# A hybrid decoder step on one core: rows of w_u fetched three steps ahead, a last tile on 128 partitions, and sample attention moved beside the first expert choice

## The chip, the cores and the metric

One core of one Trainium2 chip runs the whole program. The metric is device time in microseconds (us), the median of several runs; smaller is better.

## What is computed

One layer for 1040 prompt positions (16 meta tokens and 1024 tokens) and 32 sample tokens (8 sequences of 4), all in float32:

```
h = rmsnorm(x) @ w_in -> q | k | v | p           # 4 heads, QK-norm, partial rotary
a = softmax(q1 k1) - lam * softmax(q2 k2)        # differential attention; the sample reads a paged cache
x = x + concat(rmsnorm(a v), pool_mix(p)) @ w_out
xb = rmsnorm(x)
q = xb @ w_query;  s = q . sub_keys              # 8 heads x 2 halves x 128 keys
top 16 of each half -> 256 sums -> top 16        # 128 experts of 16384 for each token
a = gelu(sum_d xb * w_u[eidx]) * softmax(top)
x = x + sum_k a_k * w_v[eidx_k]
```

Each of the 1072 tokens reads 128 rows of w_u and 128 rows of w_v, 4 KB each.

## The kernel before

**Tiles and stages.** The tokens lie in nine tiles of 128 rows. The last one (number 8) has 48 rows in use: 16 prompt tokens and the 32 sample tokens. A head stage (`head`) makes q, k, v and the pooled branch of all tiles. Then `fold` multiplies w_query with the sub-keys (16 folds) into `w_route`. From there on two programs run beside each other in every engine, written out by hand, step by step:

- `a_part(k, t)`, steps k = 0 to 127, makes the attention of tile t, the output projection, the routing scores and the choice of experts. The class `Plan` says at which k each piece stands: head h (h = 0 to 3) has its scores at 1+9h to 4+9h, VectorE's scaling at 5+9h and 6+9h, ScalarE's exponentials at 6+9h and 7+9h, TensorE's flips at 11+9h and on; `project` is 49 to 64, the residual x1 is formed at 65, `route` is 68 to 99, ScalarE takes the scores at 76, 84, 92 and 100, and the choice (`top_part`, 40 pieces on VectorE) is spread over k = 77 to 119; at `promote` = 122 the first 64 indices are handed on.
- `g_step(t, k)` works expert number k of tile t. GpSimd fetches 128 rows of w_u and 128 rows of w_v with two indirect DMAs (L540, L546) into slot `SLOT[k]` of a ring of five (four in `big`, one called `slot`). VectorE forms the dot products (L1415), ScalarE does the GELU (L987), the gate (L999) and a diagonal matrix (L1003), and TensorE adds diag @ row into `Y` (L819), four instructions for a step.

In the main loop each engine does `g_step(t, k)` and then `a_part(k, t + 1)`. All engines work strictly in the order of their program, so a wait inside `a_part` holds up the `g_step`s behind it.

**The ring.** The u half of a slot is given back (`u_free`) by ScalarE after the GELU of that step; the v half (`v_free`) by TensorE after its multiply. GpSimd's program is one loop that alternates u of step k and v of step k - 1, with a wait for the free half before each.

```
    if k < steps:  wait u_free[SLOT[k]];    fetch w_u rows of step k
    if k > 0:      wait v_free[SLOT[k-1]];  fetch w_v rows of step k-1
```

**The turn of a tile.** `promote(t)` on VectorE waits until the last w_v rows of the tile before have landed, since it overwrites the indices, copies them, and forms the new `h2c`; then come the first dot product, and `finish`, which copies `Y` out.

**The last tile.** Its 48 rows use only 48 lanes, so the 128 experts are folded onto two groups of lanes: experts 0 to 63 on lanes 0 to 47, experts 64 to 127 on lanes 64 to 111 (`FOLD` = 64, `ROWSF` = 112). It has 64 steps, on 112 partitions. Lanes 48 to 63 carry rows of the padding.

**The first tile.** Before the loop, `a_part(k, 0)` runs alone, the first 48 steps of it in threes behind each fold. Beside it for t = 0 stands the attention of the sample tokens over the cache (`sample`, `sample_scores` L708 and L710, `sample_values` L734), two groups of 20 steps from `sample0` = 55 on. It borrows the slots 2 to 4 of the ring, `diag`, `h2c` and the accumulator `Y`, and gives them back in `sample_out` at k = 95. `promote_lo` at k = 122 lets GpSimd start.

Of the kernel before, what the change touches and what calls it, by code (L numbers as in the profile page):

```python
# [32 lines left out]
P = 128  # L33
D = 1024
# [14 lines left out]
TILES = 9  # L49
# [30 lines left out]
KVBUF = 3  # L80
EARLY = 1
# [11 lines left out]
class Plan:  # L93
# [17 lines left out]
    sample0, samplew = project + 6, 20  # L111
# [32 lines left out]
def build(nc, x, xT, g1T, w_in, gqk, cs, mt, mst, state, w_pool, b_poolT, scaleT, wqT, skT, g2T, g2b, lams,  # L144
          rows01, w_out, subT, mask, mext, msam, ktc, vc, pages, wu, wv, iota,
          y_all, k_all, v_all, p_last, state_old):
    with ExitStack() as ctx:
# [199 lines left out]
        idx_lo, idx_hi = sem("idx_lo"), sem("idx_hi")  # L347
# [148 lines left out]
        def _(pool):  # L496
# [34 lines left out]
            def gather(r, steps):  # L531
                for k in range(steps + 1):
                    if k == 0:
                        pool.wait_ge(idx_lo, n(idx_lo))
                    if k == PICKS // 2 and k < steps:
                        pool.wait_ge(idx_hi, n(idx_hi))
                    if k < steps:
                        s = SLOT[k]
                        pool.wait_ge(u_free[s], n(u_free[s]))
                        pool.indirect_dma_start(ring[s][0:r, 0:D], None, wu,  # L540
                                                bass.IndirectOffsetOnAxis(ap=idx_c[0:r, k:k + 1], axis=0)
                                                ).then_inc(u_landed[s], 16)
                    if k > 0:
                        s = SLOT[k - 1]
                        pool.wait_ge(v_free[s], n(v_free[s]))
                        pool.indirect_dma_start(ring[s][0:r, D:2 * D], None, wv,  # L546
                                                bass.IndirectOffsetOnAxis(ap=idx_c[0:r, k - 1:k], axis=0)
                                                ).then_inc(v_landed[s], 16)

            for t in range(LAST):  # L550
                gather(P, PICKS)
            gather(ROWSF, PICKS // 2)
# [3 lines left out]
        def _(pe):  # L556
# [254 lines left out]
            def g_step(t, k, r, steps):  # L811
                s = SLOT[k]
                w = P if r == P else ROWS8
# [26 lines left out]
            for k in range(PICKS // 2):  # L840
                g_step(LAST, k, ROWSF, PICKS // 2)
# [3 lines left out]
        def _(act):  # L845
# [136 lines left out]
            def g_step(t, k, r):  # L982

                s = SLOT[k]
                w = P if r == P else ROWS8
                act.wait_ge(dot_ready, n(dot_ready))
                act.activation(gel[0:r, s:s + 1], dots[0:r, s:s + 1], ACT.Gelu).then_inc(act_own, 1)  # L987
                act.wait_ge(act_own, n(act_own))
                act.sem_inc(u_free[s], 1)
                if k == 0:  # L990
# [4 lines left out]
                    if r < P:  # L995
# [3 lines left out]
                act.activation(amp[0:r, s:s + 1], gel[0:r, s:s + 1], ACT.Copy, scale=gate_c[0:r, k:k + 1])\  # L999
# [3 lines left out]
                act.activation(diag[0:r, s * P:s * P + w], (ident if r == P else fold_id)[0:r, 0:w], ACT.Copy,  # L1003
                               scale=amp[0:r, s:s + 1]).then_inc(diag_ready, 1)
# [7 lines left out]
            for k in range(PICKS // 2):  # L1012
                g_step(LAST, k, ROWSF)
# [3 lines left out]
        def _(dve):  # L1017
# [393 lines left out]
            def g_step(t, k, r):  # L1411
# [56 lines left out]
            for k in range(EARLY, PICKS // 2):  # L1468
                g_step(LAST, k, ROWSF)
# [126 lines left out]
```

## Time and profile before

| what | value |
|---|---|
| median of 3 runs | 3684.67 us (3673.29 to 3687.18) |
| the profiled execution, its own time | 3701.57 us |
| its span, first to last instruction | 3699.4 us |
| busy TensorE, VectorE, ScalarE, GpSimd | 3073.5, 2195.3, 1423.3, 2357.1 us |
| mean granted clock of TensorE | 0.954 |
| bytes moved | 1207.86 MB, 1132.60 MB of them by GpSimd's queue |

PE is TensorE's matmul, PEld its weight load, DVE is VectorE, ACT ScalarE, POOL GpSimd, SP SyncE. Times are microseconds from the start of the span. Busy time does not contain the time that an engine needs to get from one instruction to the next; in the rows of a timeline the number in brackets is the idle time ahead of an instruction, with what ended it. "issue" means that nothing visible was waited for. For a DMA issued by POOL, the row shows the time POOL spent on it, not the transfer.

### The profile page before, as it was taken

The numbers are of one execution on the slowest core, as the hardware profiler recorded it, in microseconds if no ns is written. First come the engines' busy times: TensorE is split into PE (matmuls) and PEld (weight loads), VectorE is DVE, ScalarE is ACT, GpSimd is POOL, SyncE is SP. The second block draws the span as 40 slices with busy tenths as digits, with TensorE's granted clock in tenths as the row PEclk, the third lists the DMA queues.
The fourth block names the chain that finished last, engine by engine and source line by source line (L and its number), as shares of the span: only waits on it lengthen the run. The fifth ranks groups of instructions, "written<-read, shape, count | busy, mean of one in ns | idle before, by whom it ended". The sixth has DMA issues, their size and how long they took to land.

```text
span 3699.4 us, 32092 instructions
## 1 busy us (share of the span) xinstructions
PE 3073.5 (83%) x7658; PEld 1315.0 (36%) x7658; DVE 2195.3 (59%) x5097; ACT 1423.3 (38%) x3900; POOL 2357.1 (64%) x2195
## 2 busy tenths in 40 slices
PE   7998856997899789878987898889888987898665
PEld 3445632342334233333333333334333333333111
DVE  2223264578558754965596559556955694559433
ACT  1121105433643454345335533553355334533222
POOL 0000007777777777777777777777777776677764
PEclk9999868999999999999999999999999999999988
DMA  5224209999999999999999999999999998899999
GB/s 200 74 85 170 81 20 359 407 377 376 406 397 381 393 399 394 372 397 359 377 385 378 373 371 378 373 377 382 384 371 364 382 374 317 323 371 385 284 239 223
DMA packets 340417, 1207.86 MB, mean 326 GB/s; under 512 B 39640, under 2 KB 40024, under 8 KB 340104
## 3 DMA queue, kind: packets, MB, share of 16 engines
q0 software_dynamic: 311296, 1132.60, 82.6%
q1 hardware_dynamic: 28944, 73.30, 5.6%
q8 instruction: 62, 1.02, 0.1%
q14 instruction: 115, 0.94, 0.1%
HBM read 1191.89 MB, written 14.04 MB: 326 GB/s over the span
## 4 chain that ended last, share of the span: by engine, by line
POOL 34%; PE 28%; issue 12%; DVE 11%; DMA 8%; ACT 6%; DVEq 0%; SPq 0%; ACTq 0%; PEldq 0%; POOLq 0%
POOL big L546 14%; POOL big L540 14%; PE Y L819 12%; DMA big<-in_wv,idx_c 5%; POOL slot L540 3%; DVE big L1415 3%; POOL slot L546 3%; PE Y L576 3%; PE S L576 3%; PE S L752 2%; ACT L987 2%; PE S L644 2%; PE S L772 1%; DVE qpw L1252 1%; DMA big<-in_wu,idx_c 1%
## 5 line engine op out<-in xcount | busy, mean ns | idle before, releaser
L819 PE MATMUL Y<-big,diag 128*128 128x512 f32 (+1 forms) x3540 | 1769.1, 627 | 474.0 <-DMA big<-in_wv,idx_c 237.6
L1415 DVE CUSTOM_DVE_ANT_0 big<-big,h2c 128x1024 f32<-128x1024 f32 (+1 forms) x885 | 1081.8, 1229 | 680.0 <-DMA big<-in_wu,idx_c 651.0
L540 POOL DMA_INDIRECT big<-in_wu,idx_c x885 | 940.2, 1062 | 613.7 <-DVEq L1393 289.7
L819 PEld LDWEIGHTS Y<-big,diag 128*128 128x128 f32 (+1 forms) x3540 | 632.0, 191 | 1484.5 <-issue 962.2
L546 POOL DMA_INDIRECT big<-in_wv,idx_c x885 | 960.2, 1085 | 307.4 <-issue 255.4
L987 ACT ACTIVATE gel<-dots 128x1 f32<-128x1 f32 (+1 forms) x1088 | 219.2, 201 | 1374.2 <-DVE dots L1415 1322.7
L819 PE MATMUL Y<-slot,diag 128*128 128x512 f32 (+1 forms) x812 | 406.8, 625 | 84.2 <-ACT diag L1003 42.8
L1003 ACT ACTIVATE diag<-ident,amp 128x128 f32<-128x128 f32 x1024 | 411.2, 402 | 34.4
L999 ACT ACTIVATE amp<-gel,gate_c 128x1 f32<-128x1 f32 (+1 forms) x1088 | 320.6, 295 | 130.6 <-ACT gel L987 3.6
L1415 DVE CUSTOM_DVE_ANT_0 slot<-slot,h2c 128x1024 f32<-128x1024 f32 (+1 forms) x203 | 249.6, 1230 | 178.1 <-DMA slot<-in_wu,idx_c 171.2
L772 PE MATMUL S<-big,work 128*128 128x512 f32 x576 | 297.2, 604 | 0.0
L540 POOL DMA_INDIRECT slot<-in_wu,idx_c x203 | 222.9, 1098 | 83.9 <-issue 59.8
L546 POOL DMA_INDIRECT slot<-in_wv,idx_c x203 | 214.0, 1054 | 71.8 <-issue 58.2
L819 PEld LDWEIGHTS Y<-slot,diag 128*128 128x128 f32 (+1 forms) x812 | 143.8, 191 | 303.8 <-issue 194.5
L519 POOL TENSOR_TENSOR big<-big 128x1024 f32<-128x1024 f32 x9 | 18.1, 2014 | 245.4 <-DMA big<-in_xT 245.4
L772 PEld LDWEIGHTS S<-big,work 128*128 128x128 f32 x576 | 109.9, 193 | 134.5 <-issue 133.9
L1249 DVE MAX8 qpw<-work 128x8 f32<-128x128 f32 (+1 forms) x432 | 126.7, 327 | 37.7 <-ACTq L975 31.3
L1252 DVE FIND_INDEX8 qpw<-qpw,work 128x8 uint32<-128x128 f32 (+1 forms) x432 | 138.0, 330 | 0.0
L987 ACT ACT_TABLE_LOAD x89 | 114.2, 1283 | 9.2 <-DVE dots L1415 5.2
L576 PE MATMUL Y<-big 128*128 128x512 f32 x256 | 113.2, 601 | 4.7 <-issue 4.7
L1142 DVE CUSTOM_DVE_ANT_0 work<-S,maskw 128x1024 f32<-128x1024 f32 (+7 forms) x72 | 58.2, 808 | 93.7 <-ACTq L933 42.7
L576 PE MATMUL S<-big 128*128 128x512 f32 x256 | 111.2, 592 | 0.0
(179 smaller groups left out, 2111.9 us busy)
## 6 DMA issues: line engine op xcount, KB each, us to landing
big<-in_wu,idx_c POOLq DMA_INDIRECT x885, 6.5
big<-in_wv,idx_c POOLq DMA_INDIRECT x885, 6.5
big<-in_w_in SPq DMA_DIRECT2D x8, 1024.0 KB, 11.2
big<-in_wqT SPq DMA_DIRECT2D x4, 2048.0 KB, 7.7
big<-in_xT SPq DMA_DIRECT2D x9, 512.0 KB, 3.7
big<-in_x SPq DMA_DIRECT2D x9, 512.0 KB, 4.6
big<-in_mt SPq DMA_DIRECT2D x9, 512.0 KB, 5.1
qp_dram<-big SPq DMA_DIRECT2D x9, 512.0 KB
```

Source lines behind the costliest of these rows:

```text
L540: pool.indirect_dma_start(ring[s][0:r, 0:D], None, wu, bass.IndirectOffsetOnAxis(ap=idx_c[0:r, k:k + 1], axis=0)).then_inc(u_landed[s], 16)
L546: pool.indirect_dma_start(ring[s][0:r, D:2 * D], None, wv, bass.IndirectOffsetOnAxis(ap=idx_c[0:r, k - 1:k], axis=0)).then_inc(v_landed[s] ...
L576: mm = pe.matmul(zbank[q], hxT[par][:, c * P:(c + 1) * P], w_in_sb[:, q, c, :], start=(c == 0), stop=(c == DC - 1))
L644: mm = pe.matmul(bank_of(c, t)[:, lo:hi], qT[r, h, :], KT3[r, h, lo:hi], start=True, stop=True)
L772: mm = pe.matmul(route_bank[q], aT[:, c * P:(c + 1) * P], w_route[:, c, q * 512:(q + 1) * 512], start=(c == 0), stop=(c == DC - 1), skip_g ...
L819: mm = pe.matmul(Y[0:w, m * 512:(m + 1) * 512], diag[0:r, s * P:s * P + w], ring[s][0:r, D + m * 512:D + (m + 1) * 512], start=(k == 0), s ...
L987: act.activation(gel[0:r, s:s + 1], dots[0:r, s:s + 1], ACT.Gelu).then_inc(act_own, 1)
L999: act.activation(amp[0:r, s:s + 1], gel[0:r, s:s + 1], ACT.Copy, scale=gate_c[0:r, k:k + 1])\
L1003: act.activation(diag[0:r, s * P:s * P + w], (ident if r == P else fold_id)[0:r, 0:w], ACT.Copy, scale=amp[0:r, s:s + 1]).then_inc(diag_re ...
L1249: dve.max(values[:, g, lo:lo + 8], source[:, g, :]).then_inc(dve_own, 1)
L1252: dve.max_index(indices[:, g, lo:lo + 8], values[:, g, lo:lo + 8], source[:, g, :])\
L1415: dot = dve.tensor_tensor_reduce(out=ring[s][0:r, 0:D], in0=ring[s][0:r, 0:D], in1=h2c[0:r, :], scale=1.0, scalar=0.0, op0=ALU.mult, op1=A ...
```

## The change

The loop over GpSimd's fetches issues w_u of step k beside w_v of step k - `LEAD`, with `LEAD` = 3, and runs on across the tiles, so that the first three w_u fetches of a tile stand ahead of the last three w_v fetches of the tile before. `promote` waits for the last three w_v steps instead of the last one. The last tile's steps work on all 128 partitions instead of 112, with the same 48 columns of output. The sample attention starts at `take[0] + 2` = 78 and its `sample_out` is at 118. The first 32 indices of the first tile are handed to GpSimd when the first quarter of the choice is done (`idx_lo`, k = 86), 32 more at k = 122 (`idx_mid`). For tile 0 all folds stand ahead of all steps of `a_part`, and `scale_w_out` is at `norm` = 47.

```diff
+LEAD = 3
-    sample0, samplew = project + 6, 20
+    sample0, samplew = take[0] + 2, 20
...
-            def gather(r, steps):
-                for k in range(steps + 1):
-                    if k == 0:
-                        pool.wait_ge(idx_lo, n(idx_lo))
-                    if k == PICKS // 2 and k < steps:
-                        pool.wait_ge(idx_hi, n(idx_hi))
-                    if k < steps:
...
-                    if k > 0:
...
-            for t in range(LAST):
-                gather(P, PICKS)
-            gather(ROWSF, PICKS // 2)
+            def gather_u(t, k):
+                s = SLOT[k]
+                if k == 0:
+                    pool.wait_ge(idx_lo, n(idx_lo))
+                if t == 0 and k == 2 * TOPK:
+                    pool.wait_ge(idx_mid, n(idx_mid))
+                if t < LAST and k == PICKS // 2:
+                    pool.wait_ge(idx_hi, n(idx_hi))
+                pool.wait_ge(u_free[s], n(u_free[s]))
+                pool.indirect_dma_start(ring[s][:, 0:D], None, wu,
...
+            def gather_v(k):
+                s = SLOT[k]
+                pool.wait_ge(v_free[s], n(v_free[s]))
+                pool.indirect_dma_start(ring[s][:, D:2 * D], None, wv,
...
+            steps = [(t, k) for t in range(TILES) for k in range(PICKS if t < LAST else PICKS // 2)]
+            for i in range(len(steps) + LEAD):
+                if i < len(steps):
+                    gather_u(*steps[i])
+                if i >= LEAD:
+                    gather_v(steps[i - LEAD][1])
...
-                    mm = pe.matmul(Y[0:w, m * 512:(m + 1) * 512], diag[0:r, s * P:s * P + w],
-                                   ring[s][0:r, D + m * 512:D + (m + 1) * 512],
+                    mm = pe.matmul(Y[0:w, m * 512:(m + 1) * 512], diag[:, s * P:s * P + w],
+                                   ring[s][:, D + m * 512:D + (m + 1) * 512],
...
             for j in range(GROUPS):
                 fold(j)
-                for k in range(3 * j, 3 * j + 3):
-                    a_part(k, 0)
-            for k in range(3 * GROUPS, PICKS):
+            for k in range(PICKS):
                 a_part(k, 0)
...
             def promote(t, last=False):
 
                 if t > 0:
-                    s = SLOT[PICKS - 1]
-                    dve.wait_ge(v_landed[s], t * 16 * SLOT.count(s))
+
+                    for k in range(PICKS - LEAD, PICKS):
+                        dve.wait_ge(v_landed[SLOT[k]], (t - 1) * 16 * SLOT.count(SLOT[k]) + 16 * USE[k])
...
             for j in range(GROUPS):
                 fold(j)
-                for k in range(3 * j, 3 * j + 3):
-                    a_part(k, 0)
-            scale_w_out()
-            for k in range(3 * GROUPS, PICKS):
+            for k in range(PICKS):
                 a_part(k, 0)
+                if k == Plan.norm:
+                    scale_w_out()
+                if (0, TOPU - 1) in Plan.choice(k):
+
+                    dve.tensor_copy(idx_c[:, 0:2 * TOPK], idx_n[:, 0:2 * TOPK]).then_inc(dve_own, 1)
+                    dve.wait_ge(dve_own, n(dve_own))
+                    dve.sem_inc(idx_lo, 1)
```

**Where the fetches move.** GpSimd's queue at the start of the fetches, before (L540 is w_u, L546 is w_v; the number behind `u_free` or `v_free` is the slot):

```order
L540 DMA big<-in_wu,idx_c 128x1024 [waits pool_own,u_free0,idx_lo]
L540 DMA big<-in_wu,idx_c 128x1024 [waits u_free1]
L546 DMA big<-in_wv,idx_c 128x1024 [waits v_free0]
L540 DMA big<-in_wu,idx_c 128x1024 [waits u_free2]
L546 DMA big<-in_wv,idx_c 128x1024 [waits v_free1]
L540 DMA big<-in_wu,idx_c 128x1024 [waits u_free3]
L546 DMA big<-in_wv,idx_c 128x1024 [waits v_free2]
L540 DMA slot<-in_wu,idx_c 128x1024 [waits u_free4]
```

The same place in the changed kernel (L541 is w_u, L548 is w_v):

```order
L541 DMA big<-in_wu,idx_c 128x1024 [waits pool_own,u_free0,idx_lo]
L541 DMA big<-in_wu,idx_c 128x1024 [waits u_free1]
L541 DMA big<-in_wu,idx_c 128x1024 [waits u_free2]
L541 DMA big<-in_wu,idx_c 128x1024 [waits u_free3]
L548 DMA big<-in_wv,idx_c 128x1024 [waits v_free0]
L541 DMA slot<-in_wu,idx_c 128x1024 [waits u_free4]
L548 DMA big<-in_wv,idx_c 128x1024 [waits v_free1]
L541 DMA big<-in_wu,idx_c 128x1024 [waits u_free0]
L548 DMA big<-in_wv,idx_c 128x1024 [waits v_free2]
```

A fetch of w_v now stands behind a fetch of w_u that is three steps further on, and behind its wait for a free u half.

**Where the choice and the sample meet.** VectorE in the first tile, changed kernel, from the residual x1 (L1355) on; the pieces of the choice are L1249 to L1258, the sample's are L1187, L1188 and L1195:

```order
L1355 TENSOR_TENSOR work<-work,S 128x1024 [waits dve_own,proj_ready,x1_in]
L1362 RECIPROCAL sm<-sm 128x1 [waits dve_own,rs2_ready]
L1249 MAX qpw<-work 128x8 [waits dve_own,sc_ready]
L1249 MAX qpw<-work 128x8
L1252 MAX_INDEX qpw<-qpw,work 128x8 [waits dve_own]
L1252 MAX_INDEX qpw<-qpw,work 128x8
L1258 MATCH_REPLACE work<-qpw,work 128x128 [waits dve_own]
L1258 MATCH_REPLACE work<-qpw,work 128x128
L1187 MEMSET diag 128x640 [waits sam_in,dve_own]
L1188 MEMSET slot 128x1664
L1195 COPY diag<-big 64x4x4 [waits dve_own]
L1195 COPY diag<-big 64x4x4
```

Before, the sample's pieces L1187 to L1195 stood ahead of L1355, and the second half of the choice had none of the sample's work between its pieces.

## Rows read from the trace of the kernel before

**Rows 1.** The page: the chain that ended last, by engine.
```profile
POOL 34%; PE 28%; issue 12%; DVE 11%; DMA 8%; ACT 6%; DVEq 0%; SPq 0%; ACTq 0%; PEldq 0%; POOLq 0%
```
**Rows 2.** Windows, tiles 1 to 7 of the g steps and tile 8.
```profile
core 0: us, PE busy (x) PEld busy (x) DVE busy (x) ACT busy (x) POOL busy (x), PEclk, DMA share, GB/s
918.00:1265.00 347.00, 299.53 (x680) 121.82 (x679) 235.41 (x551) 156.91 (x440) 265.11 (x257) 0.98 1.01 393
...
2697.00:3062.00 365.00, 316.47 (x754) 132.97 (x753) 244.63 (x551) 163.84 (x444) 272.65 (x257) 0.97 0.98 373
3062.00:3452.00 390.00, 324.73 (x784) 135.70 (x782) 249.30 (x588) 167.19 (x464) 273.87 (x257) 0.97 0.93 348
3452.00:3690.00 238.00, 145.29 (x253) 29.26 (x252) 80.02 (x129) 52.97 (x191) 142.90 (x123) 0.87 1.03 244
```
**Rows 3.** Timeline of the last tile, POOL (start, duration, idle before).
```profile
3473.58 1.65 POOL L546 DMA_INDIRECT slot<-in_wv,idx_c  x1 [0.90 <-PE Y L819]
3475.53 0.92 POOL L540 DMA_INDIRECT big<-in_wu,idx_c  x1 [0.30 <-issue]
```
**Rows 4.** Timeline of the last tile, VectorE.
```profile
3473.21 1.23 DVE L1415 CUSTOM_DVE_ANT_0 big<-big,h2c 112x1024 f32<-112x1024 f32 x1 [2.54 <-DMA big<-in_wu,idx_c]
```
**Rows 5.** Windows of 20 us, the fastest stretch of the loop.
```profile
3060.00:3080.00 20.00, 17.35 (x38) 5.86 (x36) 10.07 (x15) 5.75 (x20) 15.45 (x15) 0.99 1.03 411
```
**Rows 6.** DMA of the last tile (3500 to 3600) and of tile 6's end (3000 to 3050).
```profile
big<-in_wv,idx_c POOLq DMA_INDIRECT x22, 16.7
...
big<-in_wu,idx_c POOLq DMA_INDIRECT x15, 6.2
```
**Rows 7.** Timeline at x1 of tile 3 (beside g steps of tile 2).
```profile
1430.19 0.94 POOL L546 DMA_INDIRECT big<-in_wv,idx_c  x1 [0.30 <-issue]
...
1440.17 1.22 DVE L1355 TENSOR_TENSOR work<-work,S 128x1024 f32<-128x1024 f32 x1 [3.41 <-PE S L752]
1448.03 0.20 ACT L987 ACTIVATE gel<-dots 128x1 f32<-128x1 f32 x1
1448.55 1.73 POOL L540 DMA_INDIRECT slot<-in_wu,idx_c  x1 [2.28 <-ACTq L989]
1450.59 0.93 POOL L546 DMA_INDIRECT big<-in_wv,idx_c  x1 [0.30 <-issue]
```
**Rows 8.** Timeline at the turn from tile 1 to tile 2.
```profile
1256.21 1.67 POOL L546 DMA_INDIRECT slot<-in_wv,idx_c  x1 [0.30 <-issue]
...
1266.41 0.20 ACT L987 ACTIVATE gel<-dots 128x1 f32<-128x1 f32 x1 [3.27 <-DVE dots L1415]
1270.13 0.93 POOL L540 DMA_INDIRECT big<-in_wu,idx_c  x1 [0.30 <-issue]
```
**Rows 9.** DMA issues of 555 to 560, the first fetches.
```profile
big<-in_wu,idx_c POOLq DMA_INDIRECT x2, 5.5
```
**Rows 10.** DMA issues of 2500 to 2600: median us to landing.
```profile
big<-in_wv,idx_c POOLq DMA_INDIRECT x29, 6.6
```
**Rows 11.** Groups by form, 325 to 386: TensorE's matmuls of the folds, a head's flip.
```profile
L629 PE MATMUL Y<-work,big 128*128 128x128 f32 x128 | 20.5, 329 | 5.3 <-DVEq L1098 5.3
L629 PE MATMUL S<-work,big 128*128 128x128 f32 x128 | 18.8, 309 | 0.0
...
L672 PE MATMUL T<-ident,work 128*128 128x128 f32 x4 | 1.6, 402 | 9.1 <-DVEq L1179 9.1
```
**Rows 12.** Timeline, TensorE's first `project`.
```profile
388.97 3.78 PE L752 MATMUL S<-big,work 128*128 128x512 f32 x4 [1.59 <-DVEq L1130]
```
**Rows 13.** Groups by form, 385 to 512: TensorE's matmuls of the sample and of `project`.
```profile
L734 PE MATMUL Y<-big,slot 128*128 128x128 f32 x128 | 28.5, 358 | 2.8 <-DVEq L1230 2.8
L708 PE MATMUL Y<-big,diag 128*128 128x128 f32 x128 | 20.9, 287 | 0.0
L734 PE MATMUL Y<-V,slot 48*128 48x128 f32 x64 | 19.4, 391 | 0.0
L710 PE MATMUL Y<-KT,diag 128*128 128x48 f32 x64 | 10.2, 242 | 0.0
...
L752 PE MATMUL S<-big,qpw 128*128 128x512 f32 x16 | 7.7, 605 | 0.0
```
**Rows 14.** Windows of the first tile's stages, 416 to 555.
```profile
416.00:454.00 38.00, 34.03 (x152) 23.47 (x151) 3.68 (x20) 6.32 (x10) 0.00 (x0) 0.87 0.23 68
454.00:512.00 58.00, 52.95 (x211) 35.17 (x210) 28.85 (x128) 2.55 (x6) 0.00 (x0) 0.79 0.15 46
512.00:555.00 43.00, 3.26 (x8) 1.14 (x6) 39.58 (x144) 0.69 (x1) 0.00 (x0) 0.57 0.02 6
```
**Rows 15.** Timeline at the start of the fetches: idx copy, first fetch, first GELU, eighth fetch.
```profile
555.33 0.20 DVE L1387 COPY idx_c<-idx_n 128x64 int32<-128x64 int32 x1
...
555.88 1.12 POOL L540 DMA_INDIRECT big<-in_wu,idx_c  x1 [289.67 <-DVEq L1393]
...
562.01 0.20 ACT L987 ACTIVATE gel<-dots 128x1 f32<-128x1 f32 x1 [5.12 <-DVE dots L1415]
...
567.04 1.34 POOL L540 DMA_INDIRECT slot<-in_wu,idx_c  x1 [0.30 <-issue]
```
**Rows 16.** Waits of tile 6, 2697 to 3062: who waited for whom, us, times, longest.
```profile
PE Y L819 <- ACT diag L1003: 35.2, 27, 3.0
```

More of the change, by code:

```diff
@@ L345, in build @@
         pt_ready = sem("pt_ready")
-        idx_lo, idx_hi = sem("idx_lo"), sem("idx_hi")
+        idx_lo, idx_mid, idx_hi = sem("idx_lo"), sem("idx_mid"), sem("idx_hi")
         u_free = [sem(f"u_free{s}") for s in range(SLOTS)]
@@ L809, in a_part, with g_step @@
                     route(k - at.route)
-            def g_step(t, k, r, steps):
+            def g_step(t, k, w, steps):
                 s = SLOT[k]
-                w = P if r == P else ROWS8
                 if k == 0:
@@ L840, in _ @@
             for k in range(PICKS // 2):
-                g_step(LAST, k, ROWSF, PICKS // 2)
+                g_step(LAST, k, ROWS8, PICKS // 2)
         @block.scalar
@@ L980, in a_part, with g_step @@
                     act.activation(gate_n[:, :], gate_n[:, :], ACT.Exp).then_inc(gexp_out, 1)
-            def g_step(t, k, r):
+            def g_step(t, k, w):
                 s = SLOT[k]
-                w = P if r == P else ROWS8
                 act.wait_ge(dot_ready, n(dot_ready))
-                act.activation(gel[0:r, s:s + 1], dots[0:r, s:s + 1], ACT.Gelu).then_inc(act_own, 1)
+                act.activation(gel[:, s:s + 1], dots[:, s:s + 1], ACT.Gelu).then_inc(act_own, 1)
                 act.wait_ge(act_own, n(act_own))
@@ L1002, in g_step @@
                 act.wait_ge(v_free[s], t * SLOT.count(s) + USE[k])
-                act.activation(diag[0:r, s * P:s * P + w], (ident if r == P else fold_id)[0:r, 0:w], ACT.Copy,
-                               scale=amp[0:r, s:s + 1]).then_inc(diag_ready, 1)
+                act.activation(diag[:, s * P:s * P + w], (ident if w == P else fold_id)[:, 0:w], ACT.Copy,
+                               scale=amp[:, s:s + 1]).then_inc(diag_ready, 1)
             for k in range(PICKS):
@@ L1012, in _ @@
             for k in range(PICKS // 2):
-                g_step(LAST, k, ROWSF)
+                g_step(LAST, k, ROWS8)
         @block.vector
@@ L1409, in promote, with g_step @@
                 dve.sem_inc(gate_ready, 1)
-            def g_step(t, k, r):
+            def g_step(t, k):
                 s = SLOT[k]
                 dve.wait_ge(u_landed[s], t * (16 * SLOT.count(s)) + 16 * USE[k])
-                dot = dve.tensor_tensor_reduce(out=ring[s][0:r, 0:D], in0=ring[s][0:r, 0:D], in1=h2c[0:r, :],
+                dot = dve.tensor_tensor_reduce(out=ring[s][:, 0:D], in0=ring[s][:, 0:D], in1=h2c[:, :],
                                                scale=1.0, scalar=0.0, op0=ALU.mult, op1=ALU.add,
-                                               accum_out=dots[0:r, s:s + 1])
+                                               accum_out=dots[:, s:s + 1])
                 if k < PICKS - 1:
@@ L1436, in g_rest @@
                 for k in range(EARLY, PICKS):
-                    g_step(t, k, P)
+                    g_step(t, k)
                     if k == Plan.x1n_free:
@@ L1448, in turn @@
                 for k in range(EARLY):
-                    g_step(t, k, ROWSF if last else P)
+                    g_step(t, k)
                 finish(P, SLOT[PICKS - 1])
@@ L1453, in _ @@
                 fold(j)
-                for k in range(3 * j, 3 * j + 3):
-                    a_part(k, 0)
-            scale_w_out()
-            for k in range(3 * GROUPS, PICKS):
+            for k in range(PICKS):
                 a_part(k, 0)
+                if k == Plan.norm:
[4 more added lines that the diff above has]
+                    dve.sem_inc(idx_lo, 1)
                 if k == Plan.promote:
-                    promote_lo()
+                    half = slice(2 * TOPK, PICKS // 2)
+                    dve.tensor_copy(idx_c[:, half], idx_n[:, half]).then_inc(dve_own, 1)
+                    dve.wait_ge(dve_own, n(dve_own))
+                    dve.sem_inc(idx_mid, 1)
             dve.wait_ge(sam_kept, n(sam_kept))
@@ L1463, in _ @@
             for k in range(EARLY):
-                g_step(0, k, P)
+                g_step(0, k)
             for t in range(LAST):
@@ L1468, in _ @@
             for k in range(EARLY, PICKS // 2):
[L1469 removed]
+                g_step(LAST, k)
             finish(ROWS8, SLOT[PICKS // 2 - 1])
```

18 lines of the change are left out of this document (6 added, 12 removed).

## Prediction

> **What bounds the kernel.** I read the page's chain first [rows 1]: POOL has its largest share, 34%, with another 12% of "issue". The windows of the loop say why [rows 2]. Tile 1 takes 347 us; POOL is busy 265.1 of them with 256 fetches (257 by the row), and ahead of each fetch stands a gap of 0.30 us with nothing waited for [rows 3]: 256 x 0.30 = 77, together 342 of 347. So in an ordinary tile the rate at which POOL writes out fetches is the pace, 347/128 = 2.71 us a step. A bare fetch costs POOL 0.92 us, one that begins inside VectorE's dot product 1.65 us: the one at 3473.58 ends at 3475.23, only after the dot of 3473.21 to 3474.44 [rows 3, 4]. Without such delays a step is 2 x (0.92 + 0.30) = 2.44 us; the fastest stretch, 411 GB/s [rows 5], is 1.0486 MB / 411 = 2.55 us. Tile 7 has the same POOL work, 273.9 + 77 = 351, in 390 us: 39 us are waits. The last tile is unlike the rest: 238 us for 64 steps, 3.72 each (3.76 in its middle), with POOL busy only 142.9, the DMA engines full (1.03) and 244 GB/s.
>
> The Trainium skill (Perfetto Trace Analysis, Roofline) puts a single core's ceiling at 16 DMA engines, about 435 GB/s. An estimate from it is 2.41 us a step; row 411 lies just under it, and the sum goes by 2.55 to 2.71.
>
> **The last tile.** Its step becomes an ordinary one, since the shape of fetch, dot and multiply is that of the other tiles. Nothing runs beside it, so I take 2.67 us, between 2.55 [rows 5] and 2.71 [rows 2]. The 16 more lanes bring 64 x 2 x 16 x 4 KB = 8.4 MB, already in that price. 64 x (3.76 - 2.67) = **-70 us**, bounds -58 (2.85, tile 6's 365/128 [rows 2]) and -77 (2.55). Fetches wait 16.7 us for their landing in the last tile, about 6.2 elsewhere [rows 6]; the queue that stands there is what should go.
>
> **LEAD = 3.** The fetches are as many as before, and each is issued by the same engine. What changes is how far POOL can run on while the GELUs stand still, since a w_v fetch now stands behind the w_u fetch three steps on, and that waits for the GELU five steps before it. The places are those where the data of the newest w_v is itself what the rest waits for. I found two per tile.
> - *x1* [rows 7]. TensorE's order is g step 64, the last `project`, so VectorE's x1 (L1355, 1440.17) waits for rows fetched at 1430.19; dots and GELUs 65 to 67 stand behind it. The GELU that frees the slot ends at 1448.23, and POOL had issued w_u through 71 and w_v through 70: it waited 2.28 us. From the fetch of w_v 64 to that of w_v 71 are 20.4 us, for 7 steps. With LEAD = 3 the fetch behind the same GELU is w_v 69: the same 20.4 us carry 5 steps. Two steps less, 2 x 2.67 = +5.3 us.
> - *The turn* [rows 8]. `promote` waits for w_v 127 (issued 1256.21) and the GELU of step 0 comes at 1266.41, done at 1266.61. Then w_u 5 (0.3 + 0.94) and w_v 2 at 1268.16. That is 11.95 us for three steps, which take 3 x 2.7 = 8.1 undisturbed: +3.85. Before, w_u 5 was issued at 1270.13, 3.5 us after its slot was free, so nothing was lost there.
>
> Each is 1.0 us less because the queue is empty after a pause and rows land in 5.5 instead of some 6.5 us [rows 9, 10]. Together (5.3 + 3.85 - 2.0) = 7.1 us a tile, x 8 = **+57 us**. Below: all of it may be hidden, and the rows of w_v now land later in relation to their u, when TensorE may need them less; of the 39 us of tile 7's waits part may even go: -66 in all (some 8 us a tile). Above: the same pause can arise at VectorE's wait for each head's exponentials; see the rivals.
>
> **The first tile.** Folds first: TensorE spends 39.3 us on them and waits 9.1 us for the heads' scaling [rows 11]. Cover and covered change places: the heads' pieces no longer have a fold behind which to wait, the folds run on without them. I take 0, bounds -9 and +9. Then `project`, from 389 on as now [rows 12]: 16 of its matmuls in a clean stretch take 7.7 us [rows 13], so 32 take 15.4, to 404; 31.1 us of the sample's scores no longer stand between. x1, its square root, flips: 5.5 us; 8 steps of `route` at 0.95 = 7.6; the choice starts at **418**. It needs VectorE for 28.85 + 39.58 = 68 us [rows 14], to 486. TensorE has behind 418 the other 24 steps of `route` (22.8) and the whole sample, 28.5 + 20.9 + 19.4 + 10.2 = 79.0 us [rows 13]: 418 + 101.8 = **520**. So TensorE is the later one now, and the sample's return of slots, `h2c` and `Y` at 520 sets the start. `promote` and the first dot and GELU take some 9.3 us from there, to 529.3: from 555.88 to the GELU's end at 562.21 they took 6.3 before [rows 15], and 3 more are my allowance for copying `Y` out. POOL has by then issued seven fetches, five w_u and two w_v, since the first 32 indices come early and the slots come back at 520; the eighth follows at 529.6. In the kernel before the eighth began at 567.04 [rows 15]. Gain **-37 us**. Bounds: -57, if the sample fills gaps in `route` and ends at 500, and -16, if the sample's own chain (ScalarE and VectorE between scores and values) leaves TensorE idle for 21 us, as VectorE's later steps can delay it; TensorE's clock was 0.79 in that stretch and 0.57 when it was idle [rows 14]. VectorE's queue holds the rest of the choice behind the sample's pieces, and ScalarE's exponentials stand behind the scores of both.
>
> SyncE's queue holds the same 208 instructions, and moving the sample's loads costs nothing while they have 100 us. `idx_mid` is a copy of 0.2 us [rows 15] and `promote`'s two more waits are for earlier fetches than the third: nothing.
>
> **Sum** against the profiled execution's own 3701.57: -37 - 70 + 57 = -50, 3651.6. The median of the runs lies 17 lower (3684.67), so the forecast is **3635 us**.
>
> **Rivals.**
> 1. *The lead costs nothing.* The waits that tiles 6 and 7 have at TensorE are for ScalarE's diagonal (35.2 us in tile 6 [rows 16]), not for data; a pause could be made up by POOL afterwards at 2.44 us a step against 2.71. Against it: POOL is busy or in its gap all the time. Then -37 - 70 = -107: **3578**; lower still if tile 7's waits shrink.
> 2. *The start's gain is lost*: the sample is stretched by its own chain and by the low clock. A sample that ends 27 us after 520 leaves -10 - 70 + 57 = -23: **3662**.
> 3. *Slower: the lead also pins at the heads.* In tiles 3 to 6 each of four heads holds ScalarE and VectorE for a softmax; if w_u of five steps on waits there as at x1, 16 more places of 5.3 us: +85. 57 + 85 - 107 = +35: **3720**. It decides from 13 us of lead cost a tile on (107/8). For: tile 6 already takes 365 instead of 347. Against: there no TensorE step that VectorE waits for is tied to the newest w_v.
> 4. *The padding is what is slow, and the change adds to it.* Lanes 48 to 63 all hold the same empty row and choose the same experts, so 16 lanes read one 4 KB row of w_u at once; with 128 lanes 32 do. If that makes the step 3.76 instead of 2.67 x 112/128 = 2.34, it costs 1.42 us, and twice as much is 2.67 + 2.84 = 5.5 us a step: 64 x (5.5 - 3.76) = +112. -37 + 57 + 112 = +132: **3817**. For: the DMA share is 1.03 with fewer bytes. Against: nothing else in the trace shows repeated rows to be slow, and only this tile has another shape, too.
>
> The Trainium skill (SBUF — State Buffer, Door 1: The DMA port swizzle) lets partitions 0 to 111 reach all 16 ports, and its fullest port serves 8 partitions in both shapes. By it 112 lanes would be no slower than 128, 2.67 us and not the 3.76 of the trace, which speaks for rival 4.
>
> **Chances.** Forecast 0.48, rival 1 0.23, rival 2 0.06, rival 3 0.11, rival 4 0.12. A measurement of this kernel tells about 0.5% (18 us) from no change. Faster is the forecast's case but for its edge, rival 1 and half of rival 2: 0.71. Same is 0.09. Slower, rival 4 and most of rival 3, 0.20. The range runs from 3560 (rival 1 with some waits of tile 7 gone) to 3720 (rival 3), and leaves out rival 4 and the end of rival 1.
>
> **What would show it.** In the changed profile: `sample_out` near 520 and the first w_v fetch near 522; the last tile at 2.67 us a step, about 390 GB/s, landing under 8 us; POOL's waits for ScalarE at w_u up by some 7 us a tile, at x1 and at the turn, with tile 1 at 354 us. Wrong would be: POOL without such waits (rival 1), waits at the heads (3), a last tile over 3.76 a step (4), or a first dot after 540 (2).

## The result and the profile after

| | before | changed |
|---|---|---|
| median of 4 runs | 3681.09 us | 3895.27 us (3888.63 to 3897.53) |
| ratio | | 1.0584, 95% interval 1.0542 to 1.0625 |
| profiled span | 3699.4 us | 3886.6 us |

The change makes the kernel 5.8% slower; 3635 us were forecast, in a range of 3560 to 3720. The windows of the changed kernel, for tiles 1, 6, 7 (cut at the first dot product of each tile) and 8, answer to [rows 2]:

```profile
core 0: us, PE busy (x) PEld busy (x) DVE busy (x) ACT busy (x) POOL busy (x), PEclk, DMA share, GB/s
923.50:1303.30 379.80, 307.96 (x677) 120.29 (x676) 235.86 (x550) 155.00 (x440) 279.96 (x256) 0.97 0.96 359
...
2883.00:3283.50 400.50, 325.75 (x753) 130.93 (x752) 243.63 (x550) 162.61 (x444) 279.53 (x256) 0.97 0.94 340
3283.50:3711.60 428.10, 341.80 (x781) 136.70 (x780) 249.10 (x589) 166.13 (x464) 276.42 (x256) 0.94 0.88 317
3711.60:3875.00 163.40, 119.25 (x244) 25.97 (x244) 79.66 (x128) 52.97 (x191) 122.51 (x121) 0.98 1.00 391
```

Tile 1 takes 380 us instead of 347, and tile 8 163 instead of 237. From the timeline of VectorE, between first dots: the eight tiles took 560.7 to 3452.7 = 2892 before and take 540.1 to 3711.6 = 3171.5 now. So the span's +187 is +280 in the eight tiles, -72 from the last tile's first dot to the end (-73 in its 64 steps) and -21 ahead of the first dot. These are the two profiled executions. The one of the kernel before took 3701.6 us, 20 more than its median, and the one of the changed kernel 3888.6, 7 less, so the medians lie 214 us apart; where the other 27 us stand no trace shows.

The waits of POOL, of the whole kernel (us in total, times, longest; each contains the usual 0.3 us), before:

```profile
POOL big L540 <- ACTq L989: 57.6, 32, 3.5
POOL big L546 <- PE Y L819: 51.3, 45, 2.6
POOL slot L540 <- ACTq L989: 24.1, 16, 3.3
POOL slot L546 <- PE Y L819: 13.5, 12, 2.6
```

and changed:

```profile
POOL big L541 <- ACTq L989: 265.1, 130, 8.2
POOL slot L541 <- ACTq L989: 45.2, 23, 4.0
POOL big L548 <- PE Y L823: 0.6, 2, 0.3
```

By these lines the w_u fetch now waits for a GELU 153 times instead of 48. Summed over tiles 0 to 7 of POOL's timeline, with 0.3 us taken off each gap, its waits grew from 79 to 300 us (+221), and the fetches themselves from 2192 to 2254 us (+62). Together +283, which is the tiles' +280. So POOL is still the pace, as [rows 1, 2] said; it is idle, and its fetches are longer.

**Where it waits.** In tile 1 the waits stand at w_u 5 (5.4 us), 54 (4.0), 71 and 72 (5.6), 82 (3.3), and under 1 us each at 6, 90, 98 and 106. The one at 54 shows what is going on (timeline of the changed kernel):

```profile
1068.12 0.60 PE L747 MATMUL T<-ident,maskw 128*128 128x128 f32 x4
1068.75 0.60 ACT L914 ACTIVATE work<-T 128x512 f32<-128x512 f32 x1 [6.51 <-PE T L747]
1069.54 0.20 ACT L987 ACTIVATE gel<-dots 128x1 f32<-128x1 f32 x1 [0.19 <-ACT work L914]
1070.05 0.94 POOL L541 DMA_INDIRECT big<-in_wu,idx_c  x1 [4.30 <-ACTq L989]
1070.50 0.19 ACT L987 ACTIVATE gel<-dots 128x1 f32<-128x1 f32 x1
...
1071.29 0.94 POOL L548 DMA_INDIRECT big<-in_wv,idx_c  x1 [0.30 <-issue]
1071.44 0.19 ACT L987 ACTIVATE gel<-dots 128x1 f32<-128x1 f32 x1
```

ScalarE, in its step 49, waited 6.51 us for a flip (a transpose by TensorE, L747, step 48), which in TensorE's order stands behind the multiply of step 48 and so behind rows of w_v that had only just landed. The GELU of step 50, whose dot had ended at 1063.71, stands behind ScalarE's wait. POOL needs that GELU for w_u 54, and w_v 51 stands behind w_u 54. From the issue of w_v 48 (1059.75) to that of w_u 54 (1070.05) are 10.3 us, in which POOL had only w_v 48 to 50 and w_u 52 and 53 to issue. That is the mechanism that the prediction describes at x1, but at a place that I had not looked at.

Put in general: where ScalarE or VectorE, in step k + 1, waits in `a_part` for TensorE's work of step k, the GELU of k + 2 stands behind that wait, and POOL needs it for w_u k + 7, five steps on. TensorE then has only the w_v that were issued ahead of w_u k + 7: with LEAD = 1 those up to step k + 5, five more than the one it works at (13.5 us at 2.7 us a step), with LEAD = 3 those up to k + 3, three more (some 8 us). In the rows above the chain from the issue of a w_v to the GELU that it holds up took 10 us: the first covers that, the second does not. The indices fit: x1 (step 65) gives w_u 71, the scores that ScalarE takes at 76, 84, 92 and 100 give w_u 82, 90, 98 and 106, the exponentials of head 0 at 6 and 7 give w_u 12 and 13. I call slots minus LEAD the **distance**, which is how far the w_v may run beyond the step in which ScalarE or VectorE stands: 4 before, 2 now.

At one place it is one less, in both kernels. Since 128 is no multiple of five, `SLOT` has two rounds of only four slots, steps 50 to 57, and w_u 54 to 61 follow the GELU of four steps before. That is why w_u 54 needs GELU 50 and not 49. Over the eight tiles w_u 54 alone waits 19 us in the changed kernel, at distance 1, and nothing before, at 3.

From tile 3 on the heads' places (w_u 12, 13, 21, 22, 30, 31, 39, 40, the GELUs just behind the exponentials of head 0 to 3) come on top: tile 3's waits are 35.8 us, tile 7's 75.1 (38.2 before). By place, summed over the eight tiles, before and changed:

| place | w_u | waits before | changed |
|---|---|---|---|
| the turn | 5 to 9 | 0 | 43 |
| the heads | 10 to 47 | 57 | 135 |
| flip ahead of `project` | 48 to 60 | 0 | 25 |
| x1 | 61 to 77 | 8 | 47 |
| the scores' takes | 78 to 127 | 8 | 47 |
| all w_v | | 5 | 2 |

### The profile page after: what moved, and what is told of

It is laid out like the page before. It is cut to its first block, busy times and chain, and to the rows that moved or that the text cites. A ratio compares the mean times of both kernels' runs of the same rounds, so it can differ in the third digit from the quotient of the medians.

```text
span 3886.6 us, 32101 instructions
## 1 busy us (share of the span) xinstructions
PE 3142.0 (81%) x7658; PEld 1303.2 (34%) x7658; DVE 2192.2 (56%) x5098; ACT 1409.5 (36%) x3898; POOL 2401.5 (62%) x2195
## 4 chain that ended last, share of the span: by engine, by line
POOL 32%; PE 27%; DMA 15%; issue 12%; ACT 7%; DVE 6%; ACTq 0%; DVEq 0%; SPq 0%; PEldq 0%; POOLq 0%
POOL big L541 14%; POOL big L548 13%; PE Y L823 11%; DMA big<-in_wv,idx_c 10%; DMA slot<-in_wv,idx_c 5%; POOL slot L541 3%; PE Y L581 3%; PE S L581 3%; PE S L777 2%; POOL slot L548 2%; ACT L987 2%; PE S L649 1%; DVE big L1416 1%; PE S L757 1%; PE Y L739 1%
## 5 line engine op out<-in xcount | busy, mean ns | idle before, releaser
L823 PE MATMUL Y<-big,diag 128*128 128x512 f32 (+1 forms) x3540 | 1796.5, 633 | 534.4 <-DMA big<-in_wv,idx_c 413.4
L541 POOL DMA_INDIRECT big<-in_wu,idx_c x885 | 948.3, 1072 | 781.6 <-ACTq L989 265.1
L1416 DVE CUSTOM_DVE_ANT_0 big<-big,h2c 128x1024 f32<-128x1024 f32 x885 | 1077.8, 1228 | 600.3 <-DMA big<-in_wu,idx_c 567.1
L548 POOL DMA_INDIRECT big<-in_wv,idx_c x885 | 988.8, 1117 | 269.9 <-issue 269.2
L823 PEld LDWEIGHTS Y<-big,diag 128*128 128x128 f32 (+1 forms) x3540 | 618.9, 191 | 1597.7 <-DMA big<-in_wv,idx_c 964.1
L987 ACT ACTIVATE gel<-dots 128x1 f32<-128x1 f32 x1088 | 217.4, 200 | 1254.2 <-DVE dots L1416 1204.9
L823 PE MATMUL Y<-slot,diag 128*128 128x512 f32 (+1 forms) x812 | 416.3, 637 | 131.8 <-DMA slot<-in_wv,idx_c 108.8
L999 ACT ACTIVATE amp<-gel,gate_c 128x1 f32<-128x1 f32 x1088 | 320.6, 295 | 130.5 <-ACT gel L987 3.6
L1416 DVE CUSTOM_DVE_ANT_0 slot<-slot,h2c 128x1024 f32<-128x1024 f32 x203 | 249.5, 1229 | 136.6 <-DMA slot<-in_wu,idx_c 128.9
L541 POOL DMA_INDIRECT slot<-in_wu,idx_c x203 | 222.0, 1094 | 111.7 <-issue 66.5
L548 POOL DMA_INDIRECT slot<-in_wv,idx_c x203 | 223.3, 1100 | 61.9 <-issue 61.9
L1142 DVE CUSTOM_DVE_ANT_0 work<-S,maskw 128x1024 f32<-128x1024 f32 (+7 forms) x72 | 58.3, 809 | 246.0 <-ACTq L934 126.9
L914 ACT ACTIVATE work<-T 128x512 f32<-128x512 f32 (+3 forms) x83 | 44.3, 533 | 350.2 <-PE T L677 289.0
L1249 DVE MAX8 qpw<-work 128x8 f32<-128x128 f32 (+1 forms) x432 | 126.7, 327 | 74.8 <-ACTq L976 66.2
```

The source lines that it names most:

```text
L541: pool.indirect_dma_start(ring[s][:, 0:D], None, wu, bass.IndirectOffsetOnAxis(ap=idx_c[:, k:k + 1], axis=0)).then_inc(u_landed[s], 16)
L548: pool.indirect_dma_start(ring[s][:, D:2 * D], None, wv, bass.IndirectOffsetOnAxis(ap=idx_c[:, k:k + 1], axis=0)).then_inc(v_landed[s], 16)
L823: mm = pe.matmul(Y[0:w, m * 512:(m + 1) * 512], diag[:, s * P:s * P + w], ring[s][:, D + m * 512:D + (m + 1) * 512], start=(k == 0), stop= ...
L987: act.activation(gel[:, s:s + 1], dots[:, s:s + 1], ACT.Gelu).then_inc(act_own, 1)
L999: act.activation(amp[:, s:s + 1], gel[:, s:s + 1], ACT.Copy, scale=gate_c[:, k:k + 1])\
L1142: dve.tensor_tensor_reduce(out=exp_of(c, t), in0=bank_of(c, t), in1=mask_sb[:, 0:keys_of(t)], scale=-(QK ** -0.5), scalar=3e38, op0=ALU.ad ...
```

## Experiments

**Undoing the lead, and the distance by two roads.** In the changed kernel:

```diff
-LEAD = 3
+LEAD = 1        # a_lead1; 2 in a_lead2
```
```diff
-SLOT = [s for i in range(_LONG + _SHORT) for s in range(SLOTS - 1 if 10 <= i < 10 + _SHORT else SLOTS)]
+SLOT = [k % 4 for k in range(PICKS)]        # a_lead1_ring4 (LEAD = 1), a_lead2_ring4 (LEAD = 2)
```

> The changed kernel with LEAD = 1; everything else as changed. Theory 1 (distance: a pause of the GELUs costs what the newest w_v can no longer cover, and that is slots minus lead, 5 - 1 = 4 steps here) and theory 2 (w_v simply lands late behind three w_u, whatever the ring) both expect the whole loss of the tiles (279 us) to go: first tile -21, last tile -74, so 3681 - 95 = 3586 us, POOL's waits for ScalarE back from 310 to under 85 us. If LEAD is not the cause (theory 3: 128 lanes, new start or changed waits in promote slow the tiles), it stays near 3890.

> The changed kernel with LEAD = 2, distance 5 - 2 = 3. Each wait of POOL at a w_u fetch (5, 54, 71, 82, 106, and the heads' 12, 21, 30, 39) should shrink by one step, 2.7 us, and those under 2.7 vanish: of 310 us about a third is left, 3586 + 90 = 3675 us (3640 to 3710). Theory 2, late w_v in proportion to the lead: half of 300, 3735 us.

> LEAD = 1 with a ring of four slots (SLOT[k] = k mod 4), distance 4 - 1 = 3, as with LEAD = 2 and five slots. Theory 1: as a_lead2, within 25 us of it (3675). Theory 2: as a_lead1, w_v is no later than there: 3586 to 3610.

> LEAD = 2 with four slots, distance 2, as in the changed kernel with LEAD = 3 and five. Theory 1: as the changed kernel, 3895 within 30 us. Theory 2: as a_lead2 (3675 to 3735).

Then, in a second group, LEAD = 0 in the changed kernel, and LEAD = 3 alone in the kernel before (the changed loop over the fetches, with 112 rows in the last tile, and the three waits in `promote`):

```diff
-LEAD = 3
+LEAD = 0        # a_lead0
-                    for k in range(PICKS - LEAD, PICKS):
+                    for k in range(PICKS - 1, PICKS):
```
```diff
-            for t in range(LAST):
-                gather(P, PICKS)
-            gather(ROWSF, PICKS // 2)
...
+            for i in range(len(steps) + LEAD):        # b_lead3, LEAD = 3
+                if i < len(steps):
+                    gather_u(*steps[i])
+                if i >= LEAD:
+                    gather_v(*steps[i - LEAD])
```

> The changed kernel with w_v of a step right behind its own w_u, distance 5. Theory 1: one more step of cover at every place; with LEAD = 1 POOL still waits 78 us for ScalarE, 38 of them in tile 7; some 2/3 of it should go, 3603 - 50 = 3553 us; at least no loss. Rival: w_v now waits for TensorE's multiply five steps before (no such wait is left with LEAD = 1), and holds up w_u behind it: over 3620 us.

> The kernel before with LEAD = 3 alone (its first tile, its last tile on 112 partitions). Theory 1: distance 5 - 3 = 2 costs what it costs in the changed kernel, 8 tiles x 35 us = 279, and the last tile stays at 3.76 us a step: 3681 + 279 = 3960 us (within 30). If the new start or the 128 lanes had a part in the tiles' loss: under 3900.

Measured (waits of POOL in tiles 0 to 7 at w_u / at w_v, in us, without the 0.3; the profile puts 63 of the 74 us at w_u before and 260 of the 298 in the changed kernel down to ScalarE, the rest to "issue"):

| kernel | slots, LEAD | distance | median us | ratio to before (interval) | tiles 0 to 7 | waits |
|---|---|---|---|---|---|---|
| a_lead0 | 5, 0 | 5 | 3631.5 | 0.9868 (0.9830 to 0.9905) | 2924 | 13 / 87 |
| before | 5, 1 | 4 | 3681.1 | 1 | 2892 | 74 / 5 |
| a_lead1 | 5, 1 | 4 | 3602.8 | 0.9818 (0.9779 to 0.9856) | 2889 | 76 / 6 |
| a_lead2 | 5, 2 | 3 | 3693.1 | 1.0066 (1.0037 to 1.0095) | 2973 | 125 / 2 |
| a_lead1_ring4 | 4, 1 | 3 | 3684.9 | 1.0041 (1.0012 to 1.0069) | 2958 | 126 / 10 |
| a_lead2_ring4 | 4, 2 | 2 | 3849.3 | 1.0501 (1.0458 to 1.0544) | 3126 | 260 / 3 |
| changed | 5, 3 | 2 | 3895.3 | 1.0584 (1.0542 to 1.0625) | 3172 | 298 / 2 |
| b_lead3 | 5, 3 | 2 | 3984.1 | 1.0819 (1.0772 to 1.0866) | 3179 | 288 / 2 |

LEAD = 1 takes all of the tiles' loss away. Its 3603 us are 17 above the 3586 that I expected, because I took 95 us off the median of before, and they were a difference to its profiled execution, which lies 20 us above that median; the two profiles differ by 96. b_lead3 has the whole loss, with nothing else of the change: the lead alone is to blame. The ring of four slots separates the theories. If w_v's late place in the queue were what costs, a_lead1_ring4 would have stayed at 3586 to 3610 us; it costs as much as a_lead2, 3685 against 3693, with the same 126 and 125 us of waits at w_u. At distance 2 the two roads lie 46 us apart, more than the 30 I allowed: the distance gives most of the price. Of the rest (260 against 298 us of waits) 17 us stand at w_u 54, which waits 2.5 us in all in a_lead2_ring4, whose ring has four slots everywhere, and 19 in the changed kernel, whose distance is 1 there. What is left over I did not separate. In the eight tiles the price is 69 to 84 us from distance 4 to 3, and another 168 to 198 from 3 to 2: it grows faster than the steps taken, since places with slack left show no wait until it is gone.

LEAD = 0 is where theory 1 missed: 3631, not 3553, nor even "no loss" against LEAD = 1; the rival that I had named beside it (over 3620) came true. The waits at w_u did shrink, to 13 us, but the w_v fetch now waits for TensorE:

```profile
POOL big L548 <- PE Y L823: 88.2, 61, 4.0
POOL slot L548 <- PE Y L823: 19.8, 14, 2.9
```

Its slot's v half is free only after the multiply of five steps before, and a w_u that is free stands behind it. So of the four values tried LEAD = 1 is best, between two waits.

**One place taken away.** If waits stand where VectorE or ScalarE wait for the newest multiply, then moving one such place must remove its waits and leave the others. In the changed kernel (LEAD = 3):

```diff
-    x1 = project + 2 * DC
+    x1 = project + 2 * DC + 3
```

> The changed kernel, LEAD = 3, with x1 and all that stands behind it (route, choice, promote) three steps later on every engine, while project stays. Theory 1: x1 no longer waits for the multiply of the newest rows, so the waits of POOL at w_u 71 and 72 (5.1 to 6.8 us a tile) go and do not come back elsewhere: 3895 - 45 = 3850 us. Rival: the distance of 2 only moves the pause to the next place of the chain (flips, route): 3885 to 3900.

3837.87 us, ratio 1.0451 (1.0410 to 1.0492), 57 us less than the changed kernel. The timeline at x1 of tile 1, changed:

```profile
1114.33 0.93 POOL L548 DMA_INDIRECT slot<-in_wv,idx_c  x1 [0.30 <-issue]
1119.05 1.40 POOL L541 DMA_INDIRECT big<-in_wu,idx_c  x1 [3.79 <-ACTq L989]
...
1115.67 1.22 DVE L1355 TENSOR_TENSOR work<-work,S 128x1024 f32<-128x1024 f32 x1 [8.66 <-PE S L757]
```

and in a_x1late:

```profile
1109.36 1.22 DVE L1355 TENSOR_TENSOR work<-work,S 128x1024 f32<-128x1024 f32 x1 [0.68 <-PE S L757]
1109.79 0.94 POOL L548 DMA_INDIRECT big<-in_wv,idx_c  x1 [0.30 <-issue]
...
1111.03 1.96 POOL L541 DMA_INDIRECT slot<-in_wu,idx_c  x1 [0.30 <-issue]
...
1113.29 1.32 POOL L548 DMA_INDIRECT big<-in_wv,idx_c  x1 [0.30 <-issue]
```

VectorE's wait fell from 8.66 to 0.68 us, and POOL has no wait at w_u 71 and 72 in any tile; over the eight tiles its waits fell from 298 to 255. The pause did not move on to the route. But the other places did not stay quite as they were: of the 46 us that went at x1 19 came back at the turn and the heads, while 15 more went at w_u 54 and behind x1. The fetches took 14 us less, which with the 42 us of waits is, to 1 us, what the eight tiles gained (55).

**The last tile.** Two kernels from the one before, b_fetch128 and b_distinct:

```diff
-            gather(ROWSF, PICKS // 2)
+            gather(P, PICKS // 2)
```
```diff
-                dve.tensor_copy(idx_c[:, half], idx_n[:, half]).then_inc(dve_own, 1)
+                dve.tensor_copy(idx_c[0:ROWS8 if last else P, half], idx_n[0:ROWS8 if last else P, half]).then_inc(dve_own, 1)
```

> The kernel before, in whose last tile only the fetches are on 128 partitions; dot, GELU and multiply stay on 112. Shape theory (a fetch of 112 rows is slow, one of 128 not): last tile 163 to 170 us instead of 237, 3681 - 70 = 3611 us. If the engines' work on 112 partitions had made the difference: 3681 or more.

> The kernel before, last tile on 112 partitions, but lanes 48 to 63 keep the indices of tile 7, so that no two of them ask for the same row. Shape theory: the last tile stays at 3.76 us a step, 3681 us. Repeated-row theory (my rival 4, which the changed kernel's 2.56 us with twice the repeated lanes already speaks against): 2.3 to 2.7 us a step, 3681 - 70 = 3611 us.

b_fetch128: 3622.50 us, ratio 0.9850 (0.9812 to 0.9889). b_distinct: 3667.27 us, ratio 0.9980 (0.9950 to 1.0010). The windows of the last tile, b_fetch128 first, then b_distinct:

```profile
3448.40:3611.80 163.40, 119.50 (x251) 26.12 (x252) 78.81 (x127) 52.97 (x191) 122.92 (x123) 1.00 1.02 406
```
```profile
3441.90:3650.70 208.80, 124.17 (x251) 26.63 (x252) 78.91 (x127) 52.98 (x191) 140.85 (x121) 0.98 1.03 278
```

Fetching 128 rows instead of 112 is the whole gain: 406 GB/s for 244, while dot, GELU and multiply stay on 112. By the traces the 112 rows without the repeated ones take 209 us instead of 237, so the shape costs 208.8 - 163.4 = 45 us and the 16 lanes that ask for one row another 28. The medians of the same session (3679.3 for the kernel before) confirm the shape and leave the repeated rows open: b_distinct lies 45 us above b_fetch128, but only 12 below the kernel before, with an interval of -4 to 18 us, which contains 0 and not 28. What speaks for an effect is the mean step of the last tile, 3.76 us in both traces with the repeated rows on 112 lanes (before and b_lead3) and 3.31 in b_distinct. Why 112 rows are slow no run shows. With 128 rows 32 such lanes cost nothing that shows: the tile runs at the rate of the fastest stretch in [rows 5].

**The start.** With LEAD = 1, the sample at two other places:

```diff
-    sample0, samplew = take[0] + 2, 20
+    sample0, samplew = route, 20        # a_lead1_s68; project + 6 in a_lead1_s55
```

> LEAD = 1, and the sample where it was before the change (project + 6 = 55); folds first, the early 32 indices and 128 lanes stay. If the move of the sample brings most of the start's gain: first GELU at 550 to 555, 3603 + 11 = 3614 us. If folds first and the early indices bring it: 541 to 545, 3603.

> LEAD = 1, and the sample starts with route (68) instead of two steps behind the first take (78). The trace of the changed kernel shows the sample's second values alone on TensorE from 495 to 527 at 7.6 us for a group that took 4.2 at full clock. With route beside them TensorE should not fall idle before: first GELU at 527 instead of 541.6, 3603 - 14 = 3589 us. If the choice's later start (about 430 for 415) counts in full: 3603 or a little more.

a_lead1_s55: 3613.99 us, first GELU at 559.9; a_lead1_s68: 3607.38 us, at 540.3; a_lead1 itself has its first dot at 542.2 (559.9 and 540.3 belong to dots at 558.7 and 539.0). In the medians the three (0.9822, 0.9812 and 0.9818 of before) can't be told apart; the traces can: the sample's move brings 16.5 us of the 18.5 by which the first dot of a_lead1 is earlier than 560.7, folds first and the early indices some 2. In a_lead1_s68 the slots come back 15 us earlier than in the changed kernel, and POOL then waits 18 us for the first GELU, because VectorE's choice ends no sooner:

```profile
520.36 0.94 POOL L541 DMA_INDIRECT slot<-in_wu,idx_c  x1 [0.31 <-issue]
521.61 0.94 POOL L548 DMA_INDIRECT big<-in_wv,idx_c  x1 [0.30 <-issue]
540.76 1.40 POOL L541 DMA_INDIRECT big<-in_wu,idx_c  x1 [18.21 <-ACTq L989]
```

There TensorE is done with the sample's values at 510.7, but VectorE's last piece of the choice ends at 534.7 (535.4 in the changed kernel). VectorE is now the later one, so a still earlier sample should gain nothing; I did not run one.

**The fastest version.** LEAD = 1 with the later x1, in the changed kernel:

```diff
-LEAD = 3
+LEAD = 1
-    x1 = project + 2 * DC
+    x1 = project + 2 * DC + 3
```

> The changed kernel with LEAD = 1 and with x1 and all behind it three steps later, a candidate for the fastest version. Theory 1: at distance 4 the place at x1 costs only 0.7 to 2.1 us a tile (w_u 72), so at most 8 us go: 3595 to 3603 us. If the later x1 itself helped a_x1late by more than its wait (57 us where 45 were expected), 3590 or less.

3584.26 us, ratio 0.9723 (0.9677 to 0.9768), the fastest of all kernels run. POOL's waits in the eight tiles are 73 us against a_lead1's 81, and its fetches took 2177 us against 2191. So the second expectation (3590 or less) came true, but only some 8 of the 19 us are waits; why its fetches are shorter I did not test.

## Why the prediction was wrong

**What bounds the kernel** was read rightly: the added time is POOL's idle time and its longer fetches, to 3 us in 280.

**LEAD = 3 (+57 forecast, +280 measured) is the step that failed**, where it said "I found two per tile". Those two were priced too low: at the turn and at x1 the waits grew by 82 us in the eight tiles for 57 (in tile 1, 5.4 us for the turn, with 3.85 - 1.0 forecast, and 5.6 for x1, with 5.3 - 1.0). Another 141 us came from places that the sum did not have: 77 at the heads, 25 at the flip ahead of `project`, 39 at the scores' takes. I looked for places where POOL waited already [rows 7]. With a distance of 4 most of them showed no wait at all: tile 1's waits were 4 us in sum. They were still there, with a slack under two steps. What should have been read is the slack of every place at which ScalarE or VectorE waits for TensorE, as I did for the turn, where "3.5 us" of slack turned into 5.4 of wait. The fetches themselves, 62 us longer, had no term at all.

**Rival 3** named the heads, priced them at 5.3 us each in four tiles, 85 us in all, and was given 0.11. The waits at the heads grew by 54 us in those four tiles and by 18 in tile 7. The argument against it, that "no TensorE step that VectorE waits for is tied to the newest w_v", is false: TensorE works in program order, so every step of it is, as the flip of step 48 above. Its time of 3720 was still 175 us short, since it too left out the flip ahead of `project`, the takes and the longer fetches. The bound on the high side came from two places and one kind of place; a bound from the mechanism, ten places a tile with up to two steps (5.4 us) each, is 430 us in all and would have held 3895.

**Rival 1** (the lead costs nothing) is refuted by a_lead1: 292 us below the changed kernel.

**The last tile (-70 forecast, -73 measured)** was right in the traces, at 2.55 us a step rather than 2.67; the medians of b_fetch128, which has this part of the change alone, say -57 (41 to 69). The reason given, the shape, is the one that b_fetch128 shows; it names the fetch, not dot or multiply, as what counts. **Rival 4** (the padding) is refuted as a threat, since 128 rows with 32 repeated ones ran at 406 GB/s; by the traces its reason has a part at 112 rows, 28 of the 73 us, which the medians do not confirm. The Trainium skill (SBUF — State Buffer, Door 1: The DMA port swizzle) gives a map in which partitions 0 to 111 reach all 16 ports. From it I had estimated that 112 lanes are no slower than 128; b_distinct's 278 GB/s against 406 disagrees, and the measurement decides.

**The start (-37 forecast; measured -25 at the eighth fetch, -21 at the first dot)** was mis-sized. The scheme (TensorE has route and sample behind the first take) was right. 520 became 529.9 for the slots' return, and 529.3 became 541.6 for the first GELU. The terms of the first: the choice began at 413.5 and not at 418 (-4.5), TensorE was busy 94.0 us from there to the sample's last value at 526.9 and not 101.8 (-7.8), it was idle 19.3 us in between, for which the sum had nothing (+19.3), and the slots came back 3.1 us behind that last value (+3.1): together +10. So the failed term is TensorE's idle time, the sample's own chain, which the prediction names only as its bound ("idle for 21 us") and in rival 2. The work was priced too high because the groups of [rows 13] overlap in time: the scores' 20.9 + 10.2 = 31.1 us took 25.1. The longest idle time, 6.58 us, ends here:

```profile
491.92 0.47 PE L722 MATMUL T<-ident,h2c 128*128 128x128 f32 x1 [6.58 <-DVE h2c L1212]
...
494.84 1.22 PE L739 MATMUL Y<-big,slot 128*128 128x128 f32 x4 [2.02 <-DVEq L1230]
```

The clock is not what I missed, though it costs time. The sample's values, in the first and the second half of the sample (windows of L739 alone, TensorE columns; the last three are granted clock, DMA share and GB/s), changed kernel:

```profile
444.00:470.00 26.00, 16.88 (x96) 13.29 (x96) 1.00 0.37 102
494.00:528.00 34.00, 30.27 (x96) 22.81 (x96) 0.50 0.05 16
```

and before (L734):

```profile
385.00:470.00 85.00, 19.94 (x96) 15.78 (x96) 0.88 0.33 97
470.00:530.00 60.00, 23.98 (x96) 18.94 (x96) 0.70 0.05 16
```

Behind the idle time of 6.58 us the granted clock was 0.50 (1.2 GHz) instead of 1.00 (2.4 GHz) and stayed there; the same 96 matmuls took 30.3 us instead of 16.9. But in the kernel before three of the eight groups ran at that rate too (7.4 to 7.6 us a group instead of 4.2), and they are in [rows 13]: the values' 28.5 + 19.4 = 47.9 us of the sum were 47.1 in the changed kernel. The first dot is 2.3 us later still than the slots' return explains, because VectorE finishes the choice behind the sample.

## What to carry to other kernels

With a ring of n slots whose queue alternates two streams, what counts is how many steps of the later-consumed stream can be issued while the consumer of the earlier one stands still: slots minus lead, at the place where the ring has fewest. Before taking it down, list every place where one in-order engine waits for another's work of the same step or the one before, and note its slack in steps, not its present wait; waits of zero are the ones that appear. And a fetch of a few padding rows more can be cheaper than one without them: in this kernel's last tile 64 steps with 128 rows took 163 us where 112 rows took 237.

## What the runs showed of the hardware

- Indirect fetches of 112 rows of 4 KB ran at 278 GB/s with distinct rows and at 244 with 16 lanes on one row, those of 128 rows, 32 of them the same, at 406 (one trace each; on what the medians say of the repeated rows, see the last tile above). At 112 rows the fetches took 16.7 us to land [rows 6] with 16 rows alike and 14.4 with distinct ones, at 128 rows 6.6:

```profile
big<-in_wv,idx_c POOLq DMA_INDIRECT x24, 14.4
```
```profile
big<-in_wv,idx_c POOLq DMA_INDIRECT x33, 6.6
```

- A fetch that POOL begins while VectorE's dot product runs is held: over the eight tiles of the kernel before 1.18 us in the mean (1044 fetches) against 0.96 outside (1007 fetches); in the changed kernel 1.27 (959) against 0.95. After a pause the dots come back to back, 1.15 us apart, and a fetch among them takes up to 1.99. This is where the +62 us are; that the bursts cause them is my reading, no run separates it. It goes by the kind of instruction, if each fetch is put down to the one that VectorE began last before it: in the changed kernel a fetch begun inside L1416 (the dot, two inputs in SBUF) took 1.33 us in the mean (814 fetches) and one inside L1266 (two in SBUF) 1.23 (38), but one begun inside MAX8, L1249 (one input), or L1142 (one of its two inputs in PSUM) 0.94 (53 and 35), the same as with VectorE idle (735). The Trainium skill (SBUF — State Buffer, Who interferes with whom) says that a VectorE instruction with two SBUF inputs contends with a GpSimd instruction that reads SBUF; the fetch reads its indices from there, and the trace agrees.
